# First attention beside the second projection, weight casts inside the first output chunk, and stores on GpSimd's queue, in a hybrid encoder layer

### What does this kernel compute?

```python
u = rms_norm(h, norm_mix)                                   # h: (16, 2048, 1024) float32
q, k, v, xl, gl = split(einsum('bsd,de->bse', u, w_in))     # 512 | 128 | 128 | 512 | 512
q, k = rope(rms_norm(q)), rope(rms_norm(k))                 # 8 query heads, 2 kv heads, dim 64
attn_out = softmax(q k^T / 8) v                             # bidirectional, 2048 x 2048 per head
xc = centred_depthwise_conv(xl)                             # width 4
y_fwd, y_bwd = rg_lru(xc, forward), rg_lru(xc, backward)    # gates, decays, linear scan
lru_out = (y_fwd + y_bwd) * gelu(gl)
mixed = concat(rms_norm(attn_out), rms_norm(lru_out))
h = h + einsum('bse,ed->bsd', mixed, w_out)
u = rms_norm(h, norm_ffn)
ff = silu(u w_gate) * (u w_up)                              # 1024 -> 2816
return h + ff w_down
```

### What does the change do?

Attention of sequence 0 is released once the projection of sequence 0 is ordered (`gate`), and goes ahead of the projection of sequence 1 on TensorE. As long as that projection has instructions left, odd score tiles use the same pair of banks as even ones, and the other pair serves the projection. The recurrence of sequence 1 is recorded ahead of the attention of sequence 1. Stream W is gone: chunk 0 of D loads its weights in float32 with a casting DMA on GpSimd's queue and stores the bf16 copy to DRAM, from where the chunks 1 to 7 load it. The stores of A and of the output go to GpSimd's queue. The second set of D's buffers is used from chunk 1 on and takes only C's space. Estimated costs of DMA issues in the scheduler are changed.

```diff
-        self.gate = 0
+        self.gate = 10000
...
-        a_left = [sum(o["stream"][0] == "A" for o in ops)]
+        a_left = {k: sum(o["stream"] == k for o in ops) for k in ("A0", "A1")}
...
-                if a_left[0] > self.gate:
+                if a_left["A0"] > 0 or a_left["A1"] > self.gate:
                     held.append(i)
...
             elif t.kind == "S1":
-                cand = [2]
+                cand = [2] if a_left["A1"] == 0 else [0]
             elif t.kind == "O":
                 cand = [4]
             elif b_seen[0] and b_left > 0:
-                cand = [6, 7]
+                cand = [6, 7] if a_left["A1"] == 0 else [6, 7, 2, 3]
...
-        qst = [RA.alloc([128, 512], BF16) for _ in range(2)]
+        qst = [RA.alloc([128, 512], BF16) for _ in range(4)]
...
-                     after=[] if n < 2 else [sqid[2 * min(3, n - 2)]])
+                     after=[] if n < 1 else [sqid[2 * min(3, n - 1)]])
...
-                        P.op("sp", lambda e: e.dma_start(out=q_d[sq][fc, tc], in_=qst[o]),
+                        P.op("pool", lambda e: e.dma_start(out=q_d[sq][fc, tc], in_=qst[o]),
...
-                    P.op("sp", lambda e: e.dma_start(out=dst, in_=stg[b]), reads=[("stg", b)], writes=[key],
+                    P.op("pool", lambda e: e.dma_start(out=dst, in_=stg[b]), reads=[("stg", b)], writes=[key],
...
-        def rec_W():
...
-        RL = Region(arena, RB_.start, AD0)
+        RL = Region(arena, RCC.start, AD0)
...
-        LATE = 3
+        LATE = 1
...
+        def w_load(g, buf, key, group, src, dst, dkey, n):
+
+            rows = slice(n * 128, (n + 1) * 128)
+            flat = buf.rearrange("p a b -> p (a b)")
+            nb = buf.shape[1] * 32768
+            if g == 0:
+                P.op("pool", lambda e: e.dma_start(out=flat, in_=src[rows]),
+                     writes=[key], dma=group + "c", cost=0.6, nbytes=nb * 2)
+                P.op("pool", lambda e: e.dma_start(out=dst[rows], in_=flat),
+                     reads=[key], writes=[(dkey, n)], dma=group + "s", cost=0.6, nbytes=nb)
+            else:
+                P.op("sp", lambda e: e.dma_start(out=flat, in_=dst[rows]),
+                     reads=[(dkey, n)], writes=[key], dma=group, cost=0.4, nbytes=nb)
...
-                P.op("sp", lambda e, i=i, oc=oc: e.dma_start(out=outT3[:, oc, g0:g0 + 512], in_=ot[i]),
+                P.op("pool", lambda e, i=i, oc=oc: e.dma_start(out=outT3[:, oc, g0:g0 + 512], in_=ot[i]),
...
         rec_B(0)
         rec_A(1)
-        rec_W()
+        rec_C(1, ((), (), (), ()))
         rec_B(1)
-        rec_C(1, [[fin[1][n]] for n in (0, 4, 8, 12)])
         P.handoff(D_EARLY, A_KEYS)
-        P.handoff(D_LATE, BC_KEYS)
+        P.handoff(D_LATE, C_KEYS)
...
-            return {"K": 0, "A0": 0.5, "A1": 1, "C0": 2, "B0": 3, "C1": 3.2, "B1": 3.5}.get(s, 4)
+            return {"K": 0, "A0": 0.5, "B0": 1, "A1": 2, "C0": 1.5, "C1": 3.2, "B1": 3.5}.get(s, 4)
```

More of the change, by code:

```diff
@@ L241, in order @@
             if o["dma"] is not None:
-                ch = 1 if o["stream"] == "W" else 0
-                f = max(s + cost + 2.0, dma_free[ch]) + o["nbytes"] / (100e3 if ch else 180e3)
+                ch = 1 if o["eng"] == "pool" else 0
+                f = max(s + cost + 2.0, dma_free[ch]) + o["nbytes"] / 180e3
                 dma_free[ch] = f - 1.0
@@ L254, in order @@
             if o["stream"][0] == "A":
-                a_left[0] -= 1
-                if a_left[0] == self.gate:
+                a_left[o["stream"]] -= 1
+                if held and a_left["A0"] == 0 and a_left["A1"] <= self.gate:
                     for j in held:
                         ready[j] = max(ready[j], s)
-                        arrive(j)
+                        b_seen[0] = True
+                        avail[ops[j]["eng"]].append(j)
+                    held.clear()
             for j in succ[i]:
@@ L488, in build @@
         P.stream = "K"
-        P.op("sp", lambda e: e.dma_start(out=PR, in_=prm), writes=["PR"], dma="c_prm", cost=0.06, nbytes=36000)
+        P.op("sp", lambda e: e.dma_start(out=PR, in_=prm), writes=["PR"], dma="c_prm", cost=0.4, nbytes=36000)
         P.op("pool", lambda e: e.dma_start(out=cm_bf, in_=cmat), writes=["cm"], dma="c_cm", cost=1.0, nbytes=262144)
@@ L525, in build @@
                   + [("xsq", b) for b in range(4)]
-                  + [(n, b) for n in ("sqb", "rsb", "qnb", "qst") for b in range(2)]
-                  + [("stg", b) for b in range(4)])
+                  + [(n, b) for n in ("sqb", "rsb", "qnb") for b in range(2)]
+                  + [(n, b) for n in ("stg", "qst") for b in range(4)])
         def load_w_in(sqid):
@@ L546, in load_x @@
                                                           in_=xT3[:, 2 * i:2 * i + 2, g0:g0 + 512]),
-                         writes=[("xin", i)], dma="xin%d" % i, cost=0.06, nbytes=1 << 19)
+                         writes=[("xin", i)], dma="xin%d" % i, cost=0.4, nbytes=1 << 19)
                 P.op("sp", lambda e: e.dma_start(out=ropet[tc % 2], in_=rope[:, :, tc * 512:tc * 512 + 512]),
-                     writes=[("rope", tc % 2)], dma="rope%d" % (tc % 2), cost=0.06, nbytes=1 << 19)
+                     writes=[("rope", tc % 2)], dma="rope%d" % (tc % 2), cost=0.4, nbytes=1 << 19,
+                     after=[sqid[3]] if sqid else [])
             sqid = {}
@@ L616, in s3 @@
                     else:
-                        o = cq["o"] % 2
+                        o = cq["o"] % 4
                         cq["o"] += 1
@@ L620, in s3 @@
                              reads=["t1b", "t2b"], writes=[("qst", o)], cost=c_dve(512))
-                        P.op("sp", lambda e: e.dma_start(out=q_d[sq][fc, tc], in_=qst[o]),
-                             reads=[("qst", o)], writes=[("qd", sq, fc, tc)], dma="qst%d" % o, cost=0.06, nbytes=131072)
+                        P.op("pool", lambda e: e.dma_start(out=q_d[sq][fc, tc], in_=qst[o]),
+                             reads=[("qst", o)], writes=[("qd", sq, fc, tc)], dma="qst%d" % o, cost=0.6, nbytes=131072)
                 return s1, s2, s3
@@ L659, in s1 @@
                         dst, key = gl_d[sq][fc - 10, :, t0:t0 + 512], ("gld", sq, fc - 10, tc)
-                    P.op("sp", lambda e: e.dma_start(out=dst, in_=stg[b]), reads=[("stg", b)], writes=[key],
-                         dma="stg%d" % b, cost=0.06, nbytes=262144)
+                    P.op("pool", lambda e: e.dma_start(out=dst, in_=stg[b]), reads=[("stg", b)], writes=[key],
+                         dma="stg%d" % b, cost=0.6, nbytes=262144)
                 return s1, None, None
@@ L721, in load_q @@
                 P.op("sp", lambda e: e.dma_start(out=qb[n % 2], in_=q_d[sq][j, qc]),
-                     reads=[("qd", sq, j, qc)], writes=[("qb", n % 2)], dma="qb%d" % (n % 2), cost=0.06, nbytes=131072)
+                     reads=[("qd", sq, j, qc)], writes=[("qb", n % 2)], dma="qb%d" % (n % 2), cost=0.4, nbytes=131072)
             def emit_qk(si):
@@ L750, in finish @@
                                                    in_=osb[b][0:64, :].rearrange("p (u t) -> p u t", u=2)),
-                     reads=[("osb", b)], writes=[("atd", sq, qc, j)], dma="osd%d" % b, cost=0.06, nbytes=262144)
+                     reads=[("osb", b)], writes=[("atd", sq, qc, j)], dma="osd%d" % b, cost=0.4, nbytes=262144)
                 P.op("sp", lambda e: e.dma_start(out=sm_d[sq][qc, j:j + 1], in_=osb[b][64:65, :]),
-                     reads=[("osb", b)], writes=[("smd", sq, qc, j)], dma="oss%d" % b, cost=0.06, nbytes=4096)
+                     reads=[("osb", b)], writes=[("smd", sq, qc, j)], dma="oss%d" % b, cost=0.4, nbytes=4096)
                 if j == 3:
@@ L757, in finish @@
                          reads=[("smd", sq, qc, i) for i in range(4)], writes=[("smb", r)], dma="sml%d" % r,
-                         cost=0.06, nbytes=16384)
+                         cost=0.4, nbytes=16384)
                     P.op("dve", lambda e: e.reciprocal(out=smb[r], in_=smb[r]),
@@ L761, in finish @@
                     P.op("sp", lambda e: e.dma_start(out=rs_d[sq][qc].rearrange("j (a c) -> (j a) c", c=32), in_=smb[r]),
-                         reads=[("smb", r)], writes=[("rsd", sq, qc)], dma="sms%d" % r, cost=0.06, nbytes=16384)
+                         reads=[("smb", r)], writes=[("rsd", sq, qc)], dma="sms%d" % r, cost=0.4, nbytes=16384)
             def emit_pv(si):
@@ L794, in rec_C @@
                              reads=[("xld", sq, cc, t) for t in range(3)], writes=["xlp"], dma="xlp",
-                             cost=0.06, nbytes=525000)
+                             cost=0.4, nbytes=525000)
                     else:
@@ L849, in rec_C @@
                          reads=[("gld", sq, cc, 2 * h), ("gld", sq, cc, 2 * h + 1)], writes=["zg"], dma="zg",
-                         cost=0.06, nbytes=524288)
+                         cost=0.4, nbytes=524288)
```

(37 more changed lines are left out.)

### Where does the old version spend its time?

One profiled execution on the slowest core, in us unless ns is written; L12 is line 12 of the kernel. 1 busy time (PEld: TensorE's weight loads), 2 busy tenths in 40 slices (PEclk: granted clock), 3 DMA queues, 4 the chain that ended last, 5 costly groups with the idle time before them and its releaser, 6 DMA issues.

```text
span 2144.9 us, 24585 instructions; the slowest of 8 cores (2107.9 to 2144.9 us)
## 1 busy us (share of the span) xinstructions
PE 1841.4 (86%) x8113; PEld 729.9 (34%) x8272; DVE 906.6 (42%) x1159; ACT 1075.1 (50%) x1345; POOL 187.9 (9%) x132
## 2 busy tenths in 40 slices
PE   5846668646899998889888887899999999999999
PEld 2422234111233332223222332343444444444444
DVE  3537955454331214443544531534343433534342
ACT  3737756867887889888989510212120211212110
POOL 1003400242000001112111100000000000000000
PEclk9977889767999999999999999899999999999999
DMA  9685867666232222333421577347657475474642
GB/s 193 186 154 142 170 165 149 168 122 145 76 97 79 78 73 71 102 105 109 133 76 54 156 200 217 117 133 228 192 176 253 139 213 189 133 236 138 188 150 94
DMA packets 146919, 310.98 MB, mean 145 GB/s; under 512 B 18096, under 2 KB 30512, under 8 KB 146128
## 3 DMA queue, kind: packets, MB, share of 16 engines
q1 hardware_dynamic: 143312, 285.72, 44.2%
q0 software_dynamic: 3488, 23.69, 7.8%
HBM read 282.44 MB, written 69.99 MB: 164 GB/s over the span
## 4 chain that ended last, share of the span: by engine, by line
PE 66%; DMA 14%; ACT 8%; issue 5%; DVE 4%; SPq 1%; POOL 1%; POOLq 0%; DVEq 0%; ACTq 0%
PE ps_all L477 51%; PE ps_all L771 9%; PE ps_all L734 6%; DMA xl_d<-arena 4%; DMA arena<-xT 3%; ACT arena L739 2%; DMA arena<-rs_d 2%; DVE arena L806 2%; ACT arena L819 1%; DMA arena<-xl_d 1%; DMA arena<-wd_s 1%; DVE arena L842 1%; DMA arena<-gl_d 1%; ACT arena L832 1%; POOL arena L801 1%
## 5 line engine op out<-in xcount | busy, mean ns | idle before, releaser
L477 PE MATMUL ps_all<-arena 128*128 128x512 bf16 (+1 forms) x6065 | 1432.2, 380 | 212.3 <-ACT arena L819 25.5
L477 PEld LDWEIGHTS ps_all<-arena 128*128 128x128 bf16 x6224 | 608.3, 100 | 935.8 <-issue 328.8
L739 ACT ACTIVATE arena<-ps_all 128x1024 bf16<-128x1024 f32 x512 | 517.3, 1032 | 91.6 <-PE ps_all L771 73.2
L771 PE MATMUL ps_all<-arena 128*65 128x512 bf16 x1024 | 397.6, 411 | 9.0 <-DVE arena L747 5.6
L981 ACT ACTIVATE arena<-ps_all 128x512 f32<-128x512 f32 x176 | 104.9, 597 | 569.0 <-PE ps_all L477 551.2
L734 PE MATMUL ps_all<-arena 64*128 64x512 bf16 x1024 | 209.5, 404 | 78.1 <-ACT arena L739 69.8
L983 DVE SCALAR_TENSOR_TENSOR arena<-arena,ps_all 128x512 f32<-128x512 f32 x176 | 120.5, 686 | 288.6 <-ACT arena L981 287.0
L986 DVE SCALAR_TENSOR_TENSOR arena<-arena,ps_all 128x512 bf16<-128x512 f32 x176 | 120.8, 687 | 131.0 <-PE ps_all L477 126.2
L771 PEld LDWEIGHTS ps_all<-arena 128*65 128x65 bf16 x1024 | 106.2, 113 | 175.2 <-issue 133.5
L734 PEld LDWEIGHTS ps_all<-arena 64*128 64x128 bf16 x1024 | 52.7, 93 | 299.5 <-issue 299.5
L960 ACT ACTIVATE arena<-arena 128x512 bf16<-128x512 f32 x64 | 39.9, 637 | 150.5 <-DVE arena L954 120.1
(11 more groups left out here) (50 smaller groups left out, 746.4 us busy)
## 6 DMA issues: line engine op xcount, KB each, us to landing
arena<-wd_s SPq DMA_DIRECT2D x64, 704.0 KB, 5.9
arena<-wg_s SPq DMA_DIRECT2D x176, 256.0 KB, 3.1
arena<-wu_s SPq DMA_DIRECT2D x176, 256.0 KB, 3.1
arena<-xT SPq DMA_DIRECT2D x64, 512.0 KB, 8.1
arena<-wo_s SPq DMA_DIRECT2D x64, 256.0 KB, 3.1
outT<-arena SPq DMA_DIRECT2D x64, 256.0 KB, 5.6
xl_d<-arena SPq DMA_DIRECT2D x32, 256.0 KB, 7.6
gl_d<-arena SPq DMA_DIRECT2D x32, 256.0 KB, 3.6
```

Of the source, the lines that this page charges most:

```text
L477: P.op("pe", lambda e: e.matmul(t.ap(n) if ap is None else ap(t), lhsT=lhsT, rhs=rhs, start=start, stop=stop), reads=reads, writes=[t], co ...
L739: P.op("act", lambda e: e.activation(out=pb, in_=T.ap(1024), func=AF.Exp, scale=0.125), reads=[T], writes=[("Pb", si % 3)], cost=c_act(102 ...
L771: P.op("pe", lambda e, u=u, V=V: e.matmul(O.ap(1024)[0:65, u * 512:(u + 1) * 512], lhsT=V[:, stl, :], rhs=pb[:, u * 512:(u + 1) * 512], st ...
```

### What were the times without the change?

| | before |
|---|---|
| time, median of 3 runs | 2148.61 us (2141.56 to 2152.28) |
| the profiled execution's own time | 2146.48 us |
| span of the profiled core (slowest of 8; 2107.9 to 2144.9) | 2144.9 us |
| TensorE matmul busy | 1841.4 us (86%) |
| VectorE busy | 906.6 us (42%) |
| ScalarE busy | 1075.1 us (50%) |
| GpSimd busy | 187.9 us (9%) |
| HBM read, written | 282.44 MB, 69.99 MB |

### What was expected?

Transfers and waits between small steps were taken to bound the first part. 630 us up to the first attention's end, 430 for the second attention and 987 for seven chunks gave 2047, set at 2050 us, range 1980 to 2130.

### What happened to the run time?

Change in run time: -2.6%.

The kernel after takes 2091.15 us, median of 4 runs (2084.06 to 2094.44), against 2145.82 us for the kernel before (4 runs, 2141.56 to 2152.28): a ratio of 0.9738 with a 95% interval of 0.9699 to 0.9778, 56 us less. The profiled execution took 2088.22 us.

What follows compares the result with a forecast made beforehand.

Steps and rivals of the forecast that it cites:

- attention in ScalarE's gaps: First attention beside second projection and first recurrence: 1.9 us a step, 256 steps, 486 us; gaps hold ScalarE's other work.
- near 630 us: End of both projections, first recurrence and first attention, with 140 us for the first projection.
- Second attention beside second recurrence, 430 us, ending at 1060 us: Second attention, 402 us before for 253 steps, must now hold a whole output chunk, loaded with casts: 430 us.
- The 253 steps: Profile count for the second attention beside the second recurrence before the change: 402 us, with 12 tanh instructions.
- Seven chunks at 141 us: Output stage after the second attention: seven remaining chunks at 141 us each, 987 us, ending at 2047 us.
- the earlier second buffers: Output stage: double buffering from the second chunk on should save a little; no size given.
- the slower loads of the first chunk: Output stage's casting chunk: its slower loads take back what double buffering saves, leaving 2050 us.
- stores that hold the copies back (39.1 us): Projection: ScalarE idled 62.0 us before its copies, 39.1 of them for stores to xl_d, which now leave SyncE's queue.
- The slower way: Serial score step costs 2.4 us instead of 1.9, holds projection's buffers 130 us longer, ends at 2180 us; slower: 0.11.

### Why was the prediction right in direction and range, and for the wrong reason?

**The main cause.** The kernel became 56 us faster mainly because the casts of the output stage's weights, DRAM to DRAM, no longer run beside the projections. With those casts put back the ratio to the kernel before went from 0.9738 to 0.9951, 46 us of the 56. With the casts put back but cut to about 11% of their elements, and every instruction in the same order, it was 0.9747: it is the bytes of the casts that cost, not their place in the order of a queue. Counted in TensorE's weight loads, 20 us of that are lost from 120 to 540 us, beside the casts, and 24 us from there to 1200 us. Beside full casts a 256 KB store of the projection's results took 9 to 12 us to land instead of 3. The Trainium skill, "DMA: Bandwidth & Descriptors", section "Issuing engines are not separate DMA queues", says that transfers issued by different engines run on the same 16 DMA engines and interleave. The traces agree in part: a store of xl from SyncE's queue landed in 8.3 us beside the casts of GpSimd's queue (the kernel before) and in 3.0 us without them, but a store of gl in 2.9 and 2.7. The stores that took 9 to 12 us shared the casts' queue; what of the cost needs that is not shown.

**Where the time appears.** In the kernel before, TensorE ran 310 of 360 us beside the second attention (840 to 1200 us) and 256 of 300 us after it; after the change it runs 352 and 299. Up to 840 us the changed kernel is even behind, by 272 weight loads, 59 us. The late gain comes from the earlier second recurrence and the output stage's second buffers from chunk 1: with these two alone TensorE already ran 352 and 293 us there. But with casts and stores as before it was 409 loads, 89 us, behind at 840 us, and the ratio was 0.9997. Lighter transfers, with the parts that came with them, cut that lag: without the overlap it was 185 loads, 40 us, and the ratio 0.965, 74 us lower. The parts need each other: casts and stores changed alone on the kernel before gave 21 us, the earlier recurrence with the earlier buffers alone nothing, the earlier recurrence alone cost 26 us.

**The step that failed: attention in ScalarE's gaps.** The forecast was that the first attention, beside the second projection, takes 1.9 us a step, that the 0.9 us which its exponential leaves hold ScalarE's other work, and that projections, first recurrence and first attention all end near 630 us. The projection was done by 540 us, but attention had only 110 of its 256 steps then, and 256 by 820 us; from 180 to 540 us a step took about 360 / 110 = 3.3 us. The gaps were too small for what had to go into them: ScalarE was busy 307 of those 360 us, 113 of them with the exponentials and 194, or 1.8 us a step, with the projection, the recurrence and 42 table loads (54 us). VectorE was busy 156 of the first 180. The first attention thus ended later than in the kernel before, which had 250 steps by 780 us. With attention held back until the projection was ordered, and all else as changed, the kernel took 2069.34 and 2062.74 us, ratio 0.965: the overlap, which the forecast made the source of the gain, costs 19 us.

**Second attention beside second recurrence, 430 us, ending at 1060 us.** The recurrence was not there any more: the change records it ahead of the second attention, and it ran beside the first and was done by 840 us. The second attention ran from about 820 to 1180 us, 360 us; it ended 120 us later than forecast because it began 190 us late. The 253 steps that the term was read from were 245 exponentials and 8 table loads.

**Seven chunks at 141 us.** That term was too large. From 1200 us on TensorE is full, 299 of 300 us, and 2087 - 1200 = 887 us hold 1382 + 2660 = 4042 weight loads of the 8272, 0.22 us each. A chunk has about 608 of them (8 for the norms of its halves, 64, 8, 352 and 176), 134 us. The forecast let the earlier second buffers save only a little, and the slower loads of the first chunk, which casts its weights, take it back. The buffers were worth 19 to 27 us (with them back at chunk 3, 2110.16 and 2115.03 us), and that first chunk held nothing up: TensorE ran 352 of 360 us from 840 to 1200 us, and with the casts back but small, so that the first chunk loads ready bf16 weights, the ratio was 0.9747 against 0.9738. From the second attention's end on the forecast had 987 us, and it took 2087 - 1180 = 907: the smaller chunk (7 us each, 49 us) and some 0.2 chunk that was done by then offset 80 of the 120 us by luck, and so 2050 us was forecast and 2091 us measured, within the range of 1980 to 2130.

**The casts and stores.** The forecast began with the transfers as what bounds the projections, gave numbers for stores that hold the copies back (39.1 us), and then let no term of the sum stand on them. The mechanism was named and left unpriced. Of its two halves the casts were the one that counts: with the stores alone put back on SyncE's queue the kernel took 2076.34 us, ratio 0.9698, not above that of the change.

**The slower way.** A dearer score step, 2.4 us, was to hold the projection's buffers 130 us longer and end at 2180 us. The step was dearer still, 3.3 us, but it did not hold the projection to the attention's end: the projection ended by 540 us, with less than half of the attention done, 120 us later than in the kernel before and in the changed kernel without the overlap, whose last copies ran by 420 us.

What stays open: the gate matmuls of the first recurrence put behind the projection again gave 0.9847 with an interval of 0.9767 to 0.9927, too wide to say whether that order is worth next to nothing or 40 us. The change also gives the stores of q four buffers instead of two, moves the start of some loads and changes the scheduler's estimates; none of these was tried alone. The buffers of q are an unlikely cause: with casts and stores changed and two buffers kept, VectorE waited 10 us for these stores up to 600 us, against 67 before.

### What carries over to other kernels?

Before filling an engine's gaps with another stage, ask what makes the gaps and what else must go into them: here the transfers made part of them (ScalarE's idle time before the projection's copies fell from 62.0 to 30.0 us), and taking the casts out of that stage was worth 46 us, while the attention put into the gaps cost 19. Price background transfers by how much later their neighbours' transfers land, not only by whether anything waits for the background transfers themselves. Count weight loads by stretch to see where TensorE gains and where it gives back: a lead of 37 us at 540 us was gone by 840 us.

### What did the runs show of the hardware that was not expected?

- A cast from DRAM to DRAM loaded the DMA engines more than its written bytes tell. From 120 to 540 us the software queue took 40.2% of the 16 engines for 28.96 MB with full casts and 13.6% for 17.38 MB with small ones: 0.266 x 420 = 112 us of all engines for 11.6 MB more, about 104 GB/s, where the hardware queue moved 22.10 MB in 0.193 x 420 = 81 us, 273 GB/s. The sizes are those written; a cast from float32 to bf16 reads twice as much, and by the bytes read it was 207 GB/s.
- The same casts into SBUF inside the output stage's first chunk, with a store of each tile behind, cost TensorE nothing that the profile shows: 352 of 360 us busy from 840 to 1200 us, at a transfer share of 0.51. Their neighbours were late here too: from 120 to 540 us four 256 KB loads of attention's output from SyncE's queue took 17.5 us to land, where two took 2.8 in the kernel before.
- TensorE's granted clock was lower where TensorE idled: 0.78, a mean between its two levels of 1.2 and 2.4 GHz, from 120 to 360 us, where it was busy 162 of 240 us, and 1.00, the upper level, from 840 us on, where it was full.
